# Tokens loaded in two layouts instead of being transposed by TensorE, with a ninth ring buffer, in an encoder layer on eight cores

### What is the reference?

```python
def rms_norm(x, g):
    xf = x.astype(jnp.float32)
    y = xf * lax.rsqrt(jnp.mean(xf * xf, axis=-1, keepdims=True) + RMS_EPS)
    return (y * g.astype(jnp.float32)).astype(x.dtype)
...
        xn = rms_norm(x, attn_norm[l])
        proj = xn @ w_in[l]
        (g_q, g_k, g_v, g_r, g_f, g_b, n_q, n_k, n_v, m_q) = jnp.split(proj, split_points, axis=-1)
        y_gla = gla_group(g_q, g_k, g_v, g_r, g_f, g_b, ...)      # gated linear attention, 4 heads
        y_na = natten_group(n_q, n_k, n_v, ...)                   # 2-D neighbourhood attention, 8 heads
        y_mem = memory_group(m_q, mem, mem_norm[l], mem_wkv[l], ...)  # attention into 256 memory tokens
        x = x + jnp.concatenate([y_gla, y_na, y_mem], axis=-1) @ w_out[l]
        h = rms_norm(x, ffn_norm[l])
        gate, up = jnp.split(h @ ffn_w13[l], 2, axis=-1)
        x = x + (jax.nn.silu(gate) * up) @ ffn_w2[l]
```

### What does the change do?

mem and x are now each loaded twice: once with the columns on the partitions (`memT`, `xT_in`, prepared on the host), from which ScalarE and VectorE make the high and low parts directly out of SBUF, and once in token layout, for the squares (mem, x) and the residual (x). TensorE's 64 transposes go, and so do the waits tied to them. The load order at the start is new: x's first layout comes among tiles 6 to 9, and x's token layout once mem's split is done. Several small buffers (`sq_own`, `rstd_diag`, `gT`, `probs`, `mem_qT`, `na_qT`, `rT`) move into shared scratch, which makes room for a ninth ring buffer. The buffer `keys_gla` joins the ring at tile 34, when the gated keys are made (unit 51), and not at tile 42 when the neighbourhood keys are transposed; `k_e` and `memory` join at tiles 37 and 45 (35 and 44 before). Some steps of the gates and of the row norms move by a few units. The core of the diff:

```diff
-RAW_SLOTS = 8
+RAW_SLOTS = 9
-MT_BANK = (4, 5, 6, 7, 4, 5, 6, 7)
-XT_BANK = (6, 7, 6, 7, 6, 7, 6, 7)
-WARM_UP = (4, 3)
-LATE_SLOTS = (35, 42, 44, 48, 49, 50, 51, 52, 58)
+WARM_UP = 8
+LATE_SLOTS = (34, 37, 45, 49, 50, 51, 52, 53, 58)
...
         raw = [raw_ring[:, i] for i in range(RAW_SLOTS)] + [
-            k_e[:].rearrange("p h d t -> p h (d t)"), *(b[:].rearrange("p i (j c) -> p (i j) c", c=CH) for b in (keys_gla, memory)),
+            keys_gla[:].rearrange("p i (j c) -> p (i j) c", c=CH), k_e[:].rearrange("p h d t -> p h (d t)"),
+            memory[:].rearrange("p i (j c) -> p (i j) c", c=CH),
...
+        xT = [a.rearrange("p (k t) -> p k t", t=T) for a in (soft_flat, squares[:])]
+        m_tok = [k_e[:].rearrange("p h d t -> p (h d t)"), memory[:].rearrange("p i c -> p (i c)")]
...
-                    sp.wait_ge(*((g_scored, 2), (keyT, 2), (a_pv, 2), *[(unit_done, SPLIT[-1] + 1)] * (UNIT_SLOTS + 2), (px, 8)
+                    sp.wait_ge(*((g_ke, 2), (g_scored, 2), (a_pv, 2), *[(unit_done, SPLIT[-1] + 1)] * (UNIT_SLOTS + 2), (px, 8)
...
-            sp.dma_start(ident, consts[:, C_IDENT:C_IDENT + P]).then_inc(ident_landed, 16)
-            sp.dma_start(quarters[:, 0, :, 0:half_q], mem_q[0, :, :, 0:half_q]).then_inc(mem_first, 16)
+            sp.dma_start(stage[:, 0:512], memT[0, :, 0:512]).then_inc(memT_first, 16)
             sp.dma_start(raw[0][:, 0:2], first[:, 0:2]).then_inc(raw_first, 16)
...
-            sp.wait_ge(mT, 8)
-            sp.wait_ge(m_summed, 2)
+            def load_xT(i):
+                sp.dma_start(xT[i // 2][:, 4 * (i % 2):4 * (i % 2) + 4].rearrange("p k t -> p (k t)"), xT_in[i]
+                             ).then_inc(xT_landed[i], 16)
+
+            load(4)
+            load(5)
+            for t in range(NT):
+                sp.dma_start(m_tok[t], mem_tok[t]).then_inc(mem_tok_landed[t], 16)
+            load(6)
+            load_xT(0)
+            load(7)
+            load_xT(1)
+            sp.dma_start(const[:], consts).then_inc(const_landed, 16)
+            load(8)
+            load_xT(2)
+            load(9)
+            load_xT(3)
+            sp.dma_start(gate_raw, gate_w.rearrange("p (k r) -> p k r", r=RANK)).then_inc(gate_landed, 16)
+            sp.wait_ge(mT_lo, 8)
             for i in range(4):
                 sp.dma_start(quarters[:, i], x_q[i]).then_inc(x_landed[i], 16)
-            for n in range(8, TILES):
+            for n in range(10, TILES):
                 load(n)
...
-            def stationary_hi(b, bank, gains, done):
+            def stationary_hi(b, src, gains, done):
                 for k in (2 * b, 2 * b + 1):
-                    last = act.activation(A_hi[:, k, :], ps[:, bank, (k % 2) * T:(k % 2 + 1) * T], ACT.Copy,
+                    last = act.activation(A_hi[:, k, :], src(k), ACT.Copy,
                                           scale=vcol[:, gains + k:gains + k + 1])
...
-                if u in (6, 7, 20, 21):
-
-                    n, t = (0, u - 6) if u < 20 else (1, u - 20)
-                    for landed in (mem_landed, x_landed)[n]:
-                        act.wait_ge(landed, 16)
...
+                if u in (13, 14):
+                    t = u - 13
+                    act.wait_ge(mem_tok_landed[t], 16)
+                    act.activation(m_tok[t], m_tok[t], ACT.Square, accum_out=ssq_m[:, t:t + 1]).then_inc(m_summed, 1)
...
-            def tokens_T(b, bank):
-
-                for k in (2 * b, 2 * b + 1):
-                    for t in range(NT):
-                        mm = pe.transpose(ps[:, bank, (k % 2) * T + t * P:(k % 2) * T + (t + 1) * P],
-                                          quarters[:, k // 4, t, (k % 4) * P:(k % 4 + 1) * P], ident)
-                return mm
...
-                if u < 6:
-                    mem_T(u + 2)
-                if 9 <= u < 17:
-
-                    b = u - 9
-                    pe.wait_ge(x_landed[b // 2], 16)
-                    if b >= 2:
-                        pe.wait_ge(xT_lo, b - 1)
-                    tokens_T(b, XT_BANK[b]).then_inc(xT, 1)
```

### Where does the old version spend its time?

The page is one execution under the profiler, slowest core; times in us unless marked ns, Lnnn a source line. Parts: engine busy times, 40 slices in busy tenths (PEclk is TensorE's granted clock), DMA queues, the critical chain, the costliest instruction groups (busy, mean ns, idle before and its releaser), DMA issues.

```text
span 602.3 us, 5969 instructions; the slowest of 8 cores (594.9 to 602.3 us)
## 1 busy us (share of the span) xinstructions
PE 504.4 (84%) x2416; PEld 245.1 (41%) x2416; DVE 112.6 (19%) x186; ACT 131.7 (22%) x219; POOL 38.7 (6%) x43
## 2 busy tenths in 40 slices
PE   6999999999999999999987667676758676667675
PEld 2778776667656574433322122221212222222221
DVE  2466543394532002111000000000000000000002
ACT  3476642762331323002100000000000000000000
POOL 1001220031310010100000000000000000000000
PEclk9999999999999999999999999999998999999999
DMA  7979997789889999999999999999999999999991
GB/s 217 327 223 311 337 351 251 223 276 299 275 262 320 342 337 344 337 331 337 340 340 344 331 334 341 342 341 342 339 324 343 342 346 322 338 344 338 346 329 64
DMA packets 30571, 188.76 MB, mean 313 GB/s; under 512 B 3216, under 2 KB 4112, under 8 KB 9296
## 3 DMA queue, kind: packets, MB, share of 16 engines
q1 hardware_dynamic: 30544, 188.39, 93.5%
HBM read 188.11 MB, written 0.26 MB: 313 GB/s over the span
## 4 chain that ended last, share of the span: by engine, by line
DMA 52%; PE 45%; ACT 1%; DVE 0%; SPq 0%; issue 0%; ACTq 0%
DMA raw<-wstream 24%; PE ps L851 18%; PE ps L858 14%; DMA A_late<-wstream 11%; DMA stage<-wstream 11%; DMA w_late<-wstream 4%; PE ps L934 3%; PE ps L1087 2%; PE ps L865 2%; DMA stage<-mem_in 1%; PE ps L871 1%; PE ps L890 1%; PE ps L902 1%; PE ps L1022 1%; PE ps L1000 1%; PE ps L1037 1%
## 5 line engine op out<-in xcount | busy, mean ns | idle before, releaser
L858 PE MATMUL ps<-raw,x1T_s 128*64 128x512 f32 x328 | 80.9, 606 | 26.9 <-DMA raw<-wstream 26.9
L851 PE MATMUL ps<-w_hi,A_hi 128*128 128x512 f32 x160 | 66.3, 414 | 0.6 <-DVE w_lo L656 0.6
L851 PE MATMUL ps<-w_hi,A_lo 128*128 128x512 f32 x160 | 62.6, 391 | 0.0
L851 PE MATMUL ps<-w_lo,A_hi 128*128 128x512 f32 x160 | 62.6, 391 | 0.0
L667 DVE TENSOR_TENSOR hT_s<-ps,silu_g 128x256 f32<-128x256 f32 x11 | 4.7, 425 | 307.2 <-PE ps L865 307.2
L656 DVE TENSOR_TENSOR w_lo<-raw,w_hi 128x1024 fp32r<-128x1024 f32 x38 | 49.5, 1312 | 39.6 <-ACT w_hi L448 39.0
L858 PEld LDWEIGHTS ps<-raw,x1T_s 128*64 128x64 f32 x328 | 19.5, 136 | 77.2 <-DMA raw<-wstream 54.9
L858 PE MATMUL ps<-w_late,x1T_s 128*64 128x512 f32 x152 | 36.9, 604 | 15.1 <-DMA w_late<-wstream 15.1
L448 ACT ACTIVATE w_hi<-raw 128x1024 fp32r<-128x1024 f32 x38 | 39.9, 1059 | 26.0 <-PE ps L851 24.4
L858 PE MATMUL ps<-raw,own_x 128*64 128x512 f32 x160 | 39.1, 605 | 0.0
L851 PEld LDWEIGHTS ps<-w_hi,A_hi 128*128 128x128 f32 x160 | 30.2, 189 | 14.7 <-issue 5.4
(11 more groups left out here) (175 smaller groups left out, 497.0 us busy)
## 6 DMA issues: line engine op xcount, KB each, us to landing
raw<-wstream SPq DMA_DIRECT2D x101, 1024.0 KB, 24.5
w_late<-wstream SPq DMA_DIRECT2D x24, 1024.0 KB, 29.0
A_late<-wstream SPq DMA_DIRECT2D x16, 1024.0 KB, 33.3
k_e<-wstream SPq DMA_DIRECT2D x9, 1024.0 KB, 25.4
keys_gla<-wstream SPq DMA_DIRECT2D x8, 1024.0 KB, 33.2
memory<-wstream SPq DMA_DIRECT2D x8, 1024.0 KB, 25.4
stage<-wstream SPq DMA_DIRECT2D x7, 1024.0 KB, 33.3
stage<-x_in SPq DMA_DIRECT2D x4, 512.0 KB, 8.3
```

What stands on the lines that cost most here:

```text
L851: mm = pe.matmul(ps[:, BANK[c] + t, :], tokens(2 * q + k, part, t), w[:, s, k, :], start=q == 0 and k == 0 and n == 0, stop=q == 7 and k = ...
L858: mm = pe.matmul(ps[k * TQ:(k + 1) * TQ, bank, :], stationary(k), raw[slot[u // 2]][:, 2 * (u % 2) + k, :], start=first, stop=last)
```

### What were the times without the change?

| | us |
|---|---|
| time, median of 3 runs | 605.84 (604.92 to 607.24) |
| the profiled execution's own time | 604.43 |
| its span, on its slowest core | 602.3 |
| spans of the 8 cores | 594.9 to 602.3 |
| TensorE busy | 504.4 (84%) |
| VectorE, ScalarE, GpSimd busy | 112.6, 131.7, 38.7 |
| DMA moved | 188.76 MB, 313 GB/s over the span |

### What was expected?

TensorE was taken to bound the kernel early, DMA from about 200 us. The gain 10.4 + 3.1 - 4 = 9.5 us, less some stalls, left 8.8 us off 605.8 us: 597 us predicted, between 590 and 604.

### Faster or slower?

Change in run time: -0.35%.

The kernel after the change took 604.50 us (median; 605.02 us over all its 20 runs), the kernel before 606.62 us (20 runs); the ratio is 0.9965, with a 95% interval of 0.995 to 0.9981. In some runs the cores of one die have a lower granted clock and the time is longer (4 of the 20 after the change), so times, ratios and single cores are read where the clock stayed up. So it is faster by 0.2 to 0.5%, or 2.1 us, where 8.8 us (1.5%) was forecast. The profiled execution took 604.03 us, with a span of 601.8 us on its slowest core, and moved 192.95 MB, 4.2 MB more than before.

The account below looks back on a forecast made before the run.

Parts of the forecast that it names:

- TensorE sets the pace up to about 190 us: Where the change acts, TensorE sets the pace and DMA has slack; from about 200 us the other way round.
- the end moves by how much earlier the stream becomes full: DMA engines are full from 200 us at 339 GB/s; the end moves only by an earlier full stream and added loads.
- The transposes and the first wait: Units 0 to 17: removing 64 transposes saves 7.5 us, an earlier first unit 2.9 us; TensorE reaches unit 18 10.4 us earlier.
- The added 12.4 us of loads: 4.2 MB, all before unit 20, fit the DMA slack; late tiles for units 20 to 22 cost TensorE some 4 us.
- the 23.6 us of DMA slack: DMA idle time before the change: 8.4 us in the first 60 us plus 15.2 us from 60 to 177 us.
- The ninth buffer: In the load ring, one more buffer gives one more tile of lead, 3.1 us.
- The strongest way to the other side: Added loads delay early tiles, only the first 60 us' 8.4 us slack absorbs them, later stalls stay: 610 us; slower 0.07.
- The sum: TensorE's side of the gain, 10.4 + 3.1 - 4 = 9.5 us; some stalls stay, so 8.8 us of 605.8 us go.

### Why was the prediction wrong?

The main cause: the 2.1 MB of x in token layout were issued ahead of weight tiles 10 and 11, which TensorE needs before it needs the squares of x (units 20 to 23 against unit 26). By unit 17 TensorE was 6.7 us earlier than before the change on the slowest cores (7.9 us in the median of the eight); tile 11 landed at 75.30 us, and at unit 22 the lead was 0.9 us. With those 2.1 MB issued behind tile 11, and nothing else changed, the kernel took 0.9898 (0.986 to 0.9936) of the kernel before, where the change as made took 0.9965 (0.995 to 0.9981). So the place of these bytes cost about 4 of the 6.7 us by which the gain fell short (8.8 us forecast, 2.1 us measured).

Point by point:

- *TensorE sets the pace up to about 190 us, and the end moves by how much earlier the stream becomes full.* Right. With the 4.2 MB of added loads left out altogether the kernel took 599.85 us (one execution), no less than with all of them in the better order (599.05 to 602.8 us). TensorE ended its split units at the same time in both (188.9 and 188.4 us in the median of the cores), and 4.2 MB fewer loads, with the DMA engines only 0.91 busy from 60 to 177 us, brought nothing more.
- *The transposes and the first wait give TensorE 10.4 us by unit 18.* Too much. On the slowest cores the first unit came 2.5 us earlier (2.9 forecast, from a start read as 16.26 us in the chain of waits where the first matmul began at 15.58), and the lead at unit 17 was 6.7 us; in the median of the cores 1.8 and 7.9 us. Up to unit 12 the units ran at 2.8 us each as reckoned, for a lead of 7.4 us on the slowest cores; from unit 14 on ScalarE made the high parts of mem's weights and of x, the squares of mem and the copy of the memory keys out of PSUM one after another, and TensorE waited there for the low parts of the weights (0.45, 0.80 and 0.61 us at units 14 to 16).
- *The added 12.4 us of loads fit the 23.6 us of DMA slack, so TensorE loses some 4 us.* This is the step that failed. A slack that adds up over 177 us was set against loads that are due in the first 75 us. Before the change only 8.4 us of the slack lay in the first 60 us, and that on the slowest core; the DMA engines of the other seven were 0.89 to 0.94 busy there, which leaves 3.6 to 6.6 us. After the change the slowest core moved 297 GB/s there against 269, 1.7 MB more; the other 2.5 MB came later, 7.6 us at 330 GB/s, and every tile behind them with them. Where 4 us were allowed, TensorE lost 5.8 us between units 17 and 22 and another 1.3 us by the end of the split on the slowest cores, and in the median of the cores 7.0 and 3.0 us: all 7.9 us and 2.1 more. Not all of this is waiting: unit 22 itself took 4.5 us in the median of the cores where it took 2.9 us before, at a lower granted clock after the waits, and the forecast had no term for that.
- *The ninth buffer brings one tile of lead, 3.1 us.* About right, and it is all that was left. By 200 us the kernel after had moved 311 GB/s against 284, so 5.4 MB more, of which 4.2 MB are the added loads and 1.2 MB are lead: about one tile. With eight buffers it took 607.05 and 608.11 us, no better than the kernel before (607.74 us), so the ninth is worth about 2 us.
- *The strongest way to the other side (610 us: the added loads push the early tiles back, and the later stalls of the ring stay).* Half of it came true, the half about the early tiles. It did not get slower, since the later stalls did not stay: the loads caught up between 60 and 177 us (0.87 to 0.99 busy), when TensorE, no longer ahead of its old times, left room for them.

The sum was 10.4 + 3.1 - 4 us = 9.5; in the median of the cores the traces say 7.9 + 3.1 - 10.0 = 1.0 us, and 2.1 us were measured. With the 2.1 MB behind tile 11 they say 8.0 + 3.1 - 4.2 = 6.9 us, and 6.2 us were measured. So the order is not the whole of it: even then TensorE lost 4.2 us between unit 17 and the end of the split. On core 0 its waits there were 0.8 us for the norm of the memory keys on GpSimd, 0.7 us for a tile and 1.9 us for low parts of the weights; no run took these apart. The joining of the gated keys' buffer at unit 51 was not tried alone either; the load queue waited 1.2 us for it.

The rate of the stream after 200 us (335 GB/s after the change against 339 before it, in the first trace of each) is no part of the result: a second trace of the kernel before has 334 to 337 on its cores.

### What carries over to other kernels?

Slack is to be counted up to the time at which the added work is due, not over the whole stage: reckon for each tile the bytes that stand ahead of it in the queue, at the measured rate, and hold that against the time at which it is used. When a load is added to a single ordered queue, put it behind every tile that is needed earlier than its own user; here 2.1 MB moved by two tiles were worth about 4 us of 605, about twice what the whole change brought without that (2.1 us). And when work is taken from the engine that sets the pace, look which serial chain on another engine, here ScalarE's at units 14 to 16, comes next.

### What did the runs show of the hardware that was not expected?

A tile landed much later than its own transfer takes: tile 11 was issued at 51.54 us and landed at 75.30 us, 23.75 us later, in which the queue moved about 7.9 MB (331 GB/s), where one tile takes 3.1 us. That is not special to this tile: the median from issue to landing is 25.7 us over 106 such loads of that trace. With the 2.1 MB behind it tile 11 still took 23.4 us on core 0 (42.55 to 65.95 us); it came earlier since it was issued earlier. What is issued late in a full queue pays for all that was issued before it.

With all eight cores loading, each core had 334 to 339 GB/s from 200 us on. The Trainium skill's page "HBM Reference", section "Specifications (TRN2)", says that two cores share the bandwidth of one HBM domain and gives about 358 GB/s for each; the traces here lie 5 to 7% under that figure, and no run here had a core loading alone.

The wait also cost clock. From 70 to 80 us, after TensorE had waited for tiles 10 and 11, its mean granted clock was 0.52 to 0.83 on the eight cores of the kernel after (1.0 is its upper level, 2.4 GHz, and 0.5 its lower, 1.2 GHz). On core 0 it was 0.52, and unit 22 took 4.7 us; with the 2.1 MB issued behind tile 11 the same core had 1.00 in this stretch, and unit 22 took 2.9 us. The rows give us, the busy time of TensorE, its weight loads, VectorE, ScalarE and GpSimd, then the granted clock, DMA share and GB/s, first of the slowest core and of core 0 of the kernel after, then of core 0 with the loads moved:

```profile
70.00:80.00 10.00, 6.23 (x24) 2.95 (x22) 3.00 (x3) 3.16 (x4) 0.00 (x0) 0.83 1.00 326
70.00:80.00 10.00, 8.15 (x19) 4.29 (x20) 3.00 (x3) 3.97 (x5) 0.00 (x0) 0.52 1.00 343
```

```profile
70.00:80.00 10.00, 9.32 (x55) 7.33 (x54) 0.29 (x2) 1.34 (x2) 0.00 (x0) 1.00 0.99 338
```
